# Zero fill in three pieces behind weight blocks, four normalised row buffers, output gate z with rows standing, first own projections behind the keys

## The edit

- Norm phase: six input row buffers instead of four; four buffers of normalised rows instead of two; two transfers are issued in another order; the gain is copied in halves; the splits of the first two weight blocks come one tile later.
- Zero fill of z_skewed: three transfers (6, 6 and 5 chunks) instead of one, each issued right behind weight block 3, 4 and 5.
- The first two pooling projections run at the end of the key and value phase, into the two banks of kv_x, which now live on into the own phase; the key and value weight buffer becomes the third own weight buffer.
- z is no longer projected in 8 blocks of 128 columns with the weights standing (128 x 144 outputs, turned), but with the normalised rows standing, in two groups of 512 columns from four 1 MB pieces of the gate weight ring, and is then turned by eight 128 x 128 transposes. It comes after block 7 and after the last block.
- The gate ring now carries 12 pieces instead of 8. The first three are loaded behind blocks 4, 6 and 8 of 12 (before: 8, 12 and 16 of 20).

```diff
 KV_BUFS = 1
+OWN_AHEAD = 2
 NH = D // 512
 EDGE = 4
 EDGE_AT = P - N_META - EDGE
 SPREAD = DB * P + TILES * DB * EDGE
-
-OWN_KINDS = ["pool"] * POOL_GROUPS + ["q", "z"] * (HEADS // 2) + ["q"] * (HEADS // 2) + ["z"] * (HEADS // 2)
+SPREAD_END = 4 * D + SPREAD
+
+OWN_KINDS = ["pool"] * POOL_GROUPS + ["q"] * HEADS
...
-    SPLIT_AT = {3: 0, 4: 1}
+    SPLIT_AT = {4: 0, 5: 1}
     with Phase(nc, "ln0") as ph:
         room = [k[n][:].rearrange("p c h t -> p (c h t)") for n in ("KT", "VT")]
-        X = [room[0][:, u * D:(u + 1) * D] for u in range(4)]
-        H = [room[0][:, (4 + u) * D:(5 + u) * D] for u in range(2)]
+        X = [room[0][:, u * D:(u + 1) * D] for u in range(6)]
+        H = [room[0][:, (6 + u) * D:(7 + u) * D] for u in range(2)]
+        H += [room[1][:, SPREAD_END + u * D:SPREAD_END + (u + 1) * D] for u in range(2)]
...
-        h_of = lambda n: k["h_own"] if n == TILES - 1 else H[n % 2]
+        h_of = lambda n: k["h_own"] if n == TILES - 1 else H[n % len(H)]
...
-            for n in range(2, len(X)):
+            for n in range(2, 5):
                 load_rows(n)
             sp.dma_start(wba[:], io["w_ba"].rearrange("p (b c) -> p b c", c=16)).then_inc(wba_in, 16)
+            load_rows(5)
             load_block(sp, k, io, "w_kv", 0)
+            load_rows(6)
             sp.dma_start(k["second_w_kv"], io["w_kv"][1].rearrange("p (b c) -> p b c", c=P)).then_inc(k["second_in"], 16)
-            for n in range(len(X), TILES):
+            for n in range(7, TILES):
...
-                    dve.wait_ge(sig["gain_raw"], 1)
-                    nc.vector.tensor_copy(gain.rearrange("p (a b) -> p a b", a=2), k["X"][:]).then_inc(sig["gain"], 1)
+                    for i in range(2):
+                        dve.wait_ge(sig["gain_raw"], i + 1)
+                        nc.vector.tensor_copy(gain[:, i * 512:(i + 1) * 512], k["X"][:, i, :]).then_inc(sig["gain"], 1)
...
-                if n >= 2:
-                    act.wait_ge(sig["t"], n - 1)
+                if n >= len(H):
+                    act.wait_ge(sig["t"], n - len(H) + 1)
...
+    FILL_AT = {3: 0, 4: 1, 5: 2}
...
-            sp.wait_ge(sig["consts"], 4)
-            sp.dma_start(io["z_skewed"].rearrange("(c p w) -> p c w", p=P, w=SKEWED // P),
-                         ZERO.unsqueeze(1).to_broadcast([P, N_CHUNKS, SKEWED // P])).then_inc(zeroed, 16)
             for n in range(3, N):
                 sp.wait_ge(sig["wl"], n - 2)
                 load_block(sp, k, io, "w_kv", n)
+                if n in FILL_AT:
+                    cs = PARTS_16[FILL_AT[n]]
+                    sp.wait_ge(sig["consts"], 4)
+                    sp.dma_start(io["z_skewed"].rearrange("(c p w) -> p c w", p=P, w=SKEWED // P)[:, cs[0]:cs[-1] + 1],
+                                 ZERO.unsqueeze(1).to_broadcast([P, len(cs), SKEWED // P])).then_inc(zeroed, 16)
                 if n - 6 in (0, 2, 4, 6):
                     gather((n - 6) // 2)
-            for i in range(len(k["w_own"])):
+            for i in range(OWN_AHEAD):
                 load_block(sp, k, io, "w_own", i)
-            sp.wait_ge(zeroed, 16)
+            sp.wait_ge(sig["wl"], N - 2)
+            load_block(sp, k, io, "w_own", OWN_AHEAD)
+            sp.wait_ge(zeroed, 16 * len(FILL_AT))
...
+                    pe.wait_ge(sig["a1"], SUBS * PAIRS)
+                    for i in range(OWN_AHEAD):
+                        pe.wait_ge(k["w_own_in"][i], 16)
+                        for b in range(DB):
+                            nc.tensor.matmul(X[i][:, 0:WIN], k["w_own"][i][:, b, :], k["hT_win"][:, b, :], start=b == 0, stop=b == DB - 1)
...
-    load_gates_at, split_at = {8: 0, 12: 1, 16: 2}, {14: 0, 18: 1}
+    Z_GROUPS = D // GATE
+    PIECES_Z = Z_GROUPS * PARTS
+    load_at, Z_AT, TURN_AT = {4: 0, 6: 1, 8: 2}, 7, 9
...
-        M = [ph.ps(f"m{u}", [P, 512]) for u in range(2)]
+        M = [k["X"][:, u] for u in range(2)]
         MG = [ph.ps(f"mg{u}", [P, 512]) for u in range(2)]
         MP, SS = ph.ps("mixed", [P, 512]), ph.ps("ss", [P, 512])
+        TZ = MP[:].rearrange("p (h t) -> p h t", t=OWN)
...
-                if g >= GBUFS:
-                    sp.wait_ge(sig["g_lo"], g - GBUFS + 1)
+                held = g - GBUFS
+                if held >= PIECES_Z:
+                    sp.wait_ge(sig["g_lo"], held - PIECES_Z + 1)
+                elif held >= 0:
+                    sp.wait_ge(sig["z_mm"], held + 1)
...
-                sp.wait_ge(sig["mm"], n - BUFS + 1)
+                if n - BUFS >= OWN_AHEAD:
+                    sp.wait_ge(sig["mm"], n - BUFS - OWN_AHEAD + 1)
                 load_block(sp, k, io, "w_own", n)
-                if n in load_gates_at:
-                    load_gates(load_gates_at[n])
+                if n in load_at:
+                    load_gates(load_at[n])
             sp.wait_ge(k["z_stored"], 16 * SLOTS_16 * PAIRS)
             for c in range(2):
                 load_inverse(sp, k, io, c)
-            for g in range(len(load_gates_at), PIECES_G):
+            for g in range(len(load_at), PIECES_Z + PIECES_G):
...
+            def gate_z(g):
+                for p in range(g * PARTS, (g + 1) * PARTS):
+                    pe.wait_ge(g_in[p % GBUFS], 16 * (p // GBUFS + 1))
+                    for i in range(PER):
+                        b = p % PARTS * PER + i
+                        last = nc.tensor.matmul(MG[g % 2][:], k["hT_win"][:, b, LEAD:], WG[p % GBUFS][:, i, :], start=b == 0, stop=b == DB - 1)
+                    last.then_inc(sig["z_mm"], 1)
+
+            def turn_z(g):
+                pe.wait_ge(sig["z_silu"], g + 1)
+                pe.wait_ge(sig["mixed_read"], POOL_GROUPS)
+                if g:
+                    pe.wait_ge(sig["scaled"], g)
+                for j in range(GATE // HD):
+                    last = nc.tensor.transpose(TZ[:, j, :], k["O"][g][:, j * HD:(j + 1) * HD], k["ident"][:])
+                last.then_inc(sig["z_turned"], 1)
+
+            for n in range(OWN_AHEAD, N):
                 pe.wait_ge(w_in[n % BUFS], 16 * (n // BUFS + 1))
-                if n >= 2:
...
+                if n == Z_AT:
+                    gate_z(0)
+                if n == TURN_AT:
+                    turn_z(0)
+            gate_z(1)
+            for i in range(HEADS - 3, HEADS):
+                sums(i)
             pe.wait_ge(sig["h_lo"], 1)
             for p in range(PIECES_G):
                 g = p // PARTS
                 pe.wait_ge(sig["g_lo"], p + 1)
+                if p == 1:
+                    turn_z(1)
+                if g < 2 and p % PARTS == 0:
+                    pe.wait_ge(sig["z_silu"], g + 1)
...
+            def silu_z(g):
+                act.wait_ge(sig["z_mm"], (g + 1) * PARTS)
+                nc.scalar.activation(k["O"][g][:], MG[g % 2][:], ACT.Silu).then_inc(sig["z_silu"], 1)
...
+            gate_hi(0)
+            for i in range(HEADS - 2, HEADS):
+                silu_q(i)
+            silu_z(1)
+            gate_hi(1)
...
+            def scale_z(g):
+                dve.wait_ge(sig["z_turned"], g + 1)
+                nc.vector.tensor_scalar(k["Z"][:, heads_of(g), :], TZ, onorm[:], None, ALU.mult).then_inc(sig["scaled"], 1)
...
+                if n == TURN_AT + 1:
+                    scale_z(0)
+            for p in range(2):
+                gate_lo(p)
...
-            dve.wait_ge(sig["taken"], N)
-            nc.vector.tensor_scalar(k["Z"][:], k["Z"][:], onorm[:], None, ALU.mult).then_inc(sig["scaled"], 1)
...
+                if p == 2:
+                    scale_z(1)
...
-                for n, scope, bufs in (("w_own", win_scope, 2), ("w_kv", h_scope, KV_BUFS)):
-                    k[n] = [keep(scope, f"{n}{u}", [P, DB, P]) for u in range(bufs)]
-                    k[f"{n}_in"] = [nc.alloc_semaphore(f"{n}_in{u}") for u in range(bufs)]
+                for n, bufs in (("w_own", 2), ("w_kv", KV_BUFS)):
+                    k[n] = [keep(win_scope, f"{n}{u}", [P, DB, P]) for u in range(bufs)]
+                k["w_own"] += k["w_kv"]
+                for n in ("w_own", "w_kv"):
+                    k[f"{n}_in"] = [nc.alloc_semaphore(f"{n}_in{u}") for u in range(len(k[n]))]
...
-    gates = blocks(w[:, g0:], 512)
+    gates = blocks(np.concatenate([w[:, z0:b0], w[:, g0:]], axis=1), 512)
```

More of the change, by code:

```diff
@@ L226, in _ @@
             sp.dma_start(gain_row, io["ln0_g"].rearrange("(a k) -> a k", a=1)).then_inc(gain_in, 16)
+            sp.dma_start(bias_rows, io["ln0_b"].rearrange("(a b p) -> a b p", a=1, p=P).to_broadcast([2, DB, P])).then_inc(rows_in, 16)
             load_rows(1)
-            sp.dma_start(bias_rows, io["ln0_b"].rearrange("(a b p) -> a b p", a=1, p=P).to_broadcast([2, DB, P])).then_inc(rows_in, 16)
             sp.dma_start(spread_raw, io["bias_spread"]).then_inc(spread_in, 16)
-            for n in range(2, len(X)):
+            for n in range(2, 5):
                 load_rows(n)
             sp.dma_start(wba[:], io["w_ba"].rearrange("p (b c) -> p b c", c=16)).then_inc(wba_in, 16)
+            load_rows(5)
```

(70 more changed lines are left out.)

## What the kernel has to compute

```python
h = _layer_norm(concat([meta, x]), ln0_g, ln0_b)            # 1040 rows x 1024
proj = einsum('bld,dn->bln', h, w_in)
xp, qkv, z, b_logit, a_logit, gate_pool, gate_delta = split(proj)
y_pool = _causal_multiscale_pool(xp, pool_w) * pool_scale
y_a = y_pool @ w_br_pool
q, k, v = split(silu(_causal_depthwise_conv(qkv, conv_w)))
q, k = _l2norm(q) * 128**-0.5, _l2norm(k)
beta = sigmoid(b_logit)
g = -exp(a_log) * softplus(a_logit + dt_bias)
o = _gated_delta_rule_chunked(q, k, v, beta, g)             # chunks of 64, triangular solves
o = o * rsqrt(mean(o**2) + eps) * onorm_g
o = o * silu(z)
y_b = o @ w_br_delta
merged = sigmoid(gate_pool) * y_a + sigmoid(gate_delta) * y_b
h = _layer_norm(ALPHA * h + merged @ w_out, ln1_g, ln1_b)
# _peer: top-16 of product keys per head, 128 expert rows gathered per token, gelu, weighted sum
h = _layer_norm(ALPHA * h + _peer(h, ...), ln2_g, ln2_b)
```

## Where the time went without the edit

| | us |
|---|---|
| median of 3 runs (lowest, highest) | 975.7 (971.56, 1015.46) |
| the profiled execution: its time | 975.37 |
| its span, slowest core (cores: 965.3 to 973.6) | 973.6 |
| TensorE busy, of the span | 793.9 (82%) |
| VectorE busy | 565.1 (58%) |
| zero fill of z_skewed, 2184.5 KB: from issue to landing | 22.5 |
| w_kv blocks, 512 KB each: from issue to landing, median (longest) | 4.0 (15.9) |
| own phase, gate weights, 1024 KB each: from issue to landing, median | 8.1 |

### Profiler output for the unedited kernel

One profiled execution on the slowest core, in us unless ns is written; L12 is line 12 of the kernel. 1 busy time (PEld: TensorE's weight loads), 2 busy tenths in 40 slices (PEclk: granted clock), 3 DMA queues, 4 the chain that ended last, 5 costly groups with the idle time before them and its releaser, 6 DMA issues. The chain is left out here.

```text
span 973.6 us, 13577 instructions; the slowest of 8 cores (965.3 to 973.6 us)
## 1 busy us (share of the span) xinstructions
PE 793.9 (82%) x5168; PEld 568.4 (58%) x5168; DVE 565.1 (58%) x1247; ACT 261.3 (27%) x556; POOL 293.5 (30%) x295
## 2 busy tenths in 40 slices
PE   5999799999989779999979796867676776667675
PEld 3789689999988658888844682323222222223232
DVE  5634666778844446777641568473747474743434
ACT  4543334332242532323210133121212111111111
POOL 5521022200000026777600143333333344343310
PEclk9999899999989899999989799788888888988989
DMA  6255132323269511111759599999999999999994
GB/s 203 66 59 80 44 72 52 72 49 102 31 207 325 195 53 40 38 40 41 239 198 293 203 308 332 337 341 328 344 330 336 335 341 337 337 335 336 344 323 179
DMA packets 64583, 200.20 MB, mean 206 GB/s; under 512 B 31191, under 2 KB 37863, under 8 KB 46600
## 3 DMA queue, kind: packets, MB, share of 16 engines
q0 software_dynamic: 18432, 134.23, 40.7%
q1 hardware_dynamic: 37256, 62.90, 22.1%
q10 hardware_dynamic: 8832, 2.23, 1.1%
HBM read 193.79 MB, written 5.55 MB: 205 GB/s over the span
## 5 line engine op out<-in xcount | busy, mean ns | idle before, releaser
L1637 PE MATMUL peer_acc<-kT,peer_diag 128*128 128x512 f32 x168 | 93.4, 707 | 39.6 <-ACT peer_diag L1677 39.6
L1637 PE MATMUL peer_acc<-vT,peer_diag 128*128 128x512 f32 x168 | 91.2, 692 | 35.1 <-ACT peer_diag L1677 35.1
L1637 PE MATMUL peer_acc<-peer_rows,peer_diag 128*128 128x512 f32 x176 | 89.5, 666 | 37.0 <-ACT peer_diag L1677 37.0
L1637 PEld LDWEIGHTS peer_acc<-kT,peer_diag 128*128 128x128 f32 x168 | 37.1, 228 | 94.3 <-ACT peer_diag L1677 49.5
L1637 PEld LDWEIGHTS peer_acc<-peer_rows,peer_diag 128*128 128x128 f32 x176 | 36.8, 215 | 89.4 <-ACT peer_diag L1677 45.3
L1637 PEld LDWEIGHTS peer_acc<-vT,peer_diag 128*128 128x128 f32 x168 | 36.8, 226 | 87.3 <-issue 43.6
L1672 ACT ACTIVATE peer_gelu<-peer_hid 128x4 f32<-128x4 f32 (+2 forms) x36 | 7.4, 205 | 281.4 <-DVE vT L1750 100.8
L1750 DVE SCALAR_TENSOR_TENSOR peer_rows<-peer_rows,h_own 128x1024 f32<-128x1024 f32 x44 | 53.1, 1224 | 51.1 <-DMA peer_rows<-in_peer_uv,peer_idx 51.0
L1750 DVE SCALAR_TENSOR_TENSOR vT<-vT,h_own 128x1024 f32<-128x1024 f32 x42 | 51.0, 1224 | 51.4 <-DMA vT<-in_peer_uv,peer_idx 51.4
L1750 DVE SCALAR_TENSOR_TENSOR kT<-kT,h_own 128x1024 f32<-128x1024 f32 x42 | 51.0, 1224 | 51.0 <-DMA kT<-in_peer_uv,peer_idx 50.9
L607 PE MATMUL kv_m<-hT_hi,wh 128*128 128x272 f32 (+1 forms) x336 | 79.6, 342 | 0.0
(11 more groups left out here) (354 smaller groups left out, 1445.1 us busy)
## 6 DMA issues: line engine op xcount, KB each, us to landing
own_wg<-in_w_gates SPq DMA_DIRECT2D x8, 1024.0 KB, 8.1
w_kv<-in_w_kv SPq DMA_DIRECT2D x15, 512.0 KB, 4.0
w_own<-in_w_own SPq DMA_DIRECT2D x10, 512.0 KB, 5.9
own_w<-in_w_own SPq DMA_DIRECT2D x10, 512.0 KB, 5.8
kT<-in_x SPq DMA_DIRECT2D x8, 512.0 KB, 6.0
vT<-in_w_branches SPq DMA_DIRECT2D x1, 4096.0 KB, 22.3
mix_w_out<-in_w_out SPq DMA_DIRECT2D x1, 4096.0 KB, 16.3
kT<-in_w_query SPq DMA_DIRECT2D x4, 1024.0 KB, 30.8
```

Of the source, the lines that this page charges most:

```text
L1637: last = nc.tensor.matmul(ACC[:, c, :], DIAG[s % DIAGS][:], ROWS[s % RING][:, D + c * 512:D + (c + 1) * 512], start=False, stop=s == SLOTS ...
```

## Expected

TensorE's order, with a few waits, was taken as the path in the first three phases; 2.5 + 6 + 9.5 = 18 us off 975.7 gave 957.7 us. Predicted: 957.5 us, range 948 to 969.

## Timing with the edit

The edit saved 1.1% of the run time.

The kernel went from 976.35 us (median of 4) to 963.25 us (median of 4); the ratio is 0.9885, with a 95% interval of 0.9862 to 0.9907. Each median includes one execution in which the cores of one die ran at a lower granted clock; the ratio leaves it out. By the ratio that is 11.2 us off (the interval: 9.1 to 13.5 us). In the two profiled executions the slowest core went from 973.6 to 959.9 us, and the median core is 14.2 us shorter when the delta rule begins and 14.2 us shorter at the end. Everything was won in the first three phases, and nothing was given back behind them.

What follows compares the result with a forecast made beforehand.

Steps and rivals of the forecast that it cites:

- The term for the fill: Key and value phase: weight block 3 issued ahead of the zero fill removes ScalarE's and TensorE's waits, 6 us.
- Norm phase: 2.5 us said: Norm phase: four buffers remove the 3.68 us wait for transposes, the loop up to normalisation stays; 2.5 us gained.
- The step that failed: Own phase: early projections, z with standing rows and a denser stream of gate transfers, together about 9.5 us gained.
- The early projections: Own phase start: two blocks in TensorE's 4.64 us barrier gap give 4.2 us, less about 0.7 us for a later barrier.
- z with the rows standing: Own phase: z falls from 17 us to 15 us plus 1 us of transposes, 1 us gained.
- the gates 5 us: Merge gates, own phase: waits for lo parts shrink through a denser stream of transfers, 5 us back.
- The rival in the prediction: Merge gates: late pieces, lower clock, matmuls stretched 13 us, some 15 us of new waits; about 995 us; slower, chance 0.03.

## Looking back

### Why the prediction was right, and where a term was mis-sized

The prediction said 957.5 us (948 to 969), faster, more likely within 2% than beyond. Measured: 963.25 us, ratio 0.9885. Direction and range held. The sum was 18 us; 11.2 us came by the ratio, 14.2 us by the stages of the median core. The range was wide enough to take in a miss of 6 us in one term; no second error of that size made up for it.

**The main cause is the zero fill.** Cut in three and put behind weight blocks, it is most of what shortened the key and value phase from 207.7 to 199.6 us in the median core, 8.1 us of 14.2 us. The change of the fill alone, in the kernel before, gave 201.1 us for the phase, 6.6 us less, and a ratio of 0.9948 (0.9910 to 0.9986). That is nearly half of the whole, and more than any other part. Before, the fill took 22.5 us to land and was issued first; weight block 3, issued 7.6 us behind it on the same queue, took 15.9 us where the median block takes 4.0 us. ScalarE, in order, stood 7.3 us, then did its exponentials late, and TensorE, in order, stood for the first decay. That was read rightly. The Trainium skill ("DMA: Bandwidth & Descriptors", "Queues, rings and completion order") says that on each SDMA engine descriptors are consumed in ring order; the trace agrees, with these 15.9 us.

**The term for the fill was about right in size, 6 us said, 6.6 us measured, but it left out the clock.** It was taken from the slowest core's wait alone. In the median core TensorE's waits in this phase fell from 6.1 to 1.1 us (5.4 us of those before stood at the decays); the other 1.6 us are a lower clock behind the wait. In the slowest core the granted clock was 0.79 over 13 us after TensorE had stood 6.3 us, a mean between the levels of 1.2 and 2.4 GHz, and 1.00, which is 2.4 GHz, in the changed kernel over the same work; by core the lower clock cost 1.4 to 2.9 us, worked out from the clock while TensorE was busy. The Trainium skill ("TensorE: Matmul & The Clock Gate", "What's actually happening") says that the clock follows how busy the engine has been recently; the trace agrees at this stop. The 8.1 us between the two profiles hold 1.5 us more: at the start of the phase (60 to 75 us) the clock was 0.89 in seven cores before, but in two of the changed kernel. In a second profile of the changed kernel it was 0.89 in all eight cores and the phase took 201.1 us, so this part can't be put down to the change. What set it off isn't shown.

**Pieces mattered, not only the place.** With the whole fill in one transfer behind weight block 3 the phase took 205.9 us and the ratio was 0.9987 (0.9940 to 1.0035): the next block was held instead, and ScalarE stood 0.9 to 3.9 us for it, by core.

**Norm phase: 2.5 us said, 2.7 us measured** (56.8 to 54.1 us). With four buffers of normalised rows the wait for the transposes is gone; the loop of ScalarE and VectorE stays, as was said. The kernels with the old norm phase took 56.3 to 57.2 us, those with the new one 53.9 to 54.6 us.

**The step that failed is the own phase: 9.5 us said, 3.5 us measured.** Its terms:

- The early projections were to give 3.5 us: 4.2 us of work in the gap at the barrier, less 0.7 us. They brought the first mix matmul only 1.0 us nearer to the last key and value matmul (13.7 to 12.7 us), and taking them out again cost 0.8 us of that. The gap wasn't the barrier alone. Behind it ScalarE runs two table loads of 1.28 us, a logarithm and two exponentials before it empties a bank, and VectorE waited 4.20 us for constants issued behind the barrier. Before, three blocks of matmuls hid both; with two of them moved ahead, TensorE stood 4.47 us for ScalarE and, in the slowest core, 0.89 us for VectorE. The next two blocks took 4.18 and 3.69 us at a granted clock of 0.52, where 2.13 us is usual (before, the first two took 7.01 us together at 0.59, so this part was there in both). With ScalarE's copies first and the constants earlier, the step fell from 12.7 to 10.0 us: about 1 us of shorter waits, and the rest because the slow stretch of the clock now fell behind the first mix matmul.
- z with the rows standing was to give 1 us and the gates 5 us. Putting z and its ring back as they were cost 1.1 to 1.9 us between the first mix matmul and the delta rule, by how the cores are averaged, not 6 us. z itself does take less of TensorE: 2 x 7.13 us and 1.3 us of transposes against 8 x 2.2 us. It is the 5 us that failed. TensorE's idle time in the gates did fall, from 10.4 to 6.7 us in the median core (the waits for lo parts from 8.6 to 6.0 us in the profiled core). But ahead of them it rose from 2.4 to 4.3 us, 2.5 us of it for weights in transfer, and the clock there was 0.98 instead of 1.00, so that stretch became 1.1 us longer (41.2 to 42.3 us) although z needs less work. The waits in part moved and did not vanish: 1.8 us of idle time went between the first mix matmul and the delta rule, not 5.

That the start isn't what sets the phase's length was shown too: with the 2.7 us won there, the whole from the last key and value matmul to the delta rule took 88.0 us instead of 88.2 us. TensorE's waits for transfers behind the first mix matmul were the same (2.6 against 2.5 us in the median core), its waits in the gates 0.9 us longer, and the granted clock up to the gates 0.96, in three cores 0.92, where it had been 0.98. What would make the phase shorter stays open.

The rival in the prediction, late gate pieces and a slow clock through the gates, 995 us, didn't come: the gates got 3.6 us shorter.

The size of the whole gain is less firm than its cause. In a later comparison the kernel before took 968.5 us and the changed kernel's two fastest executions 962.2 and 968.7 us, where the first comparison gave 11.2 us off.

### What to carry to other kernels

A long transfer with nobody waiting for it is dear when a short one that is wanted soon stands behind it on the queue; cut it to pieces that land within the slack of the next load, and put each behind a load that is wanted. Price a stop of TensorE at its length and the slower clock behind it: here 1.4 to 2.9 us behind stops of 3.6 to 6.3 us. Before work is moved into a gap, follow what releases the instruction behind the gap: if that is another chain (a table load, constants issued behind the barrier), the gap only moves. Before a stage is called shorter, look at whether its clock or its idle time only moved to the next one.

### What the runs showed of the hardware

Two facts were not expected. The same stretch of the own phase, from first mix to first gate matmul, had a granted clock of 0.96 to 1.00 in the profiled cores of the kernels before and after, but 0.82 with the fill alone, with the whole fill moved and with the early blocks put back, with TensorE busy nearly all through (with the fill alone 46.00 of 46.00 us in one core). All three ran on one chip, where the kernel with the own phase's start changed had 0.92 to 0.96. The median core of the three took 3.0 to 4.7 us longer there than in the kernel with the same own phase or the nearest to it (45.8 and 45.9 against 41.2 us, 45.3 against 42.3 us). And the same kernel, profiled twice, had a clock of 0.89 early in the key and value phase in two cores one time and in all eight the other, worth 1.5 us. Small differences between kernels in such a phase can't be read from whole times; the lengths of stages, with the clock beside them, can.
